# Which queue loads V and the weights, and where one residual stands: the end of a transformer block with product-key experts

## The chip, the cores and the metric

The kernel runs on one core of a Trainium2 chip. Its time is the device time of one execution in microseconds (us); the kernel before takes 1620.83 us, the median of three runs (1620.69 to 1621.18). The engines are TensorE (PE in the profile; PEld is its weight load), VectorE (DVE), ScalarE (ACT), GpSimd (POOL) and SyncE (SP, which only issues DMAs here).

## What is computed

One block over 512 tokens of width 1024: attention and a convolution branch, then a product-key expert layer (PEER) with 16384 single-neuron experts. The change lies in this last layer:

```
def peer(xn, w_pq, sub_keys, u, v):
    ...
    eidx = jnp.take_along_axis(cidx, pos, axis=-1)      # 8 heads x 16 experts per token
    g = jax.nn.softmax(best, axis=-1)
    ...
        ue = jnp.take(u, it, axis=0)
        act = jax.nn.gelu(jnp.einsum("td,tkd->tk", xt, ue), approximate=False) * gt
        ve = jnp.take(v, it, axis=0)
        return jnp.einsum("tk,tkd->td", act, ve)
...
    h = h + gate2 * peer(n2, w_pq[l], sub_keys[l], peer_u[l], peer_v[l])
return rms_norm(h, g_final)
```

## The kernel before

**Two ways to do the experts.** For the last 336 of the 512 tokens (and 352 columns with padding) nothing is gathered: the kernel computes all 16384 experts densely, in 128 blocks of 128 experts, and multiplies by a weight matrix that is zero where an expert was not chosen. For the first 176 tokens it gathers rows: POOL fetches 176 x 2 groups of 128 rows of U and V by indirect DMA, and VectorE makes dot products (`dot`) and weighted sums (`add_row`) of them, about three between two dense blocks.

**A dense block o.** TensorE computes the hidden values (`hidden`, line 874, 24 matmuls) from U and the tokens; ScalarE takes the gelu (line 1304); VectorE multiplies by the weights `graw` (line 1821, "weighing"); TensorE multiplies by V and adds into PSUM (`output`, line 944, 18 matmuls). The operands are split into a rounded part and a rest: ScalarE rounds U (`round_u`, line 1181), V (line 1310) and the weighted hidden values A (line 1318), VectorE makes the rests (lines 1807, 1824, 1827). Of every four blocks one ("early", 32 in all) has had its hidden values computed in an earlier stage; the other 96 are "late". The blocks run in eight turns (`dense_turn`) of 16 (`BODY`); turns of one form are a hardware loop.

**The stage before it.** The weight matrix is built in `piece` by ScalarE from one-hot products of TensorE and is written to HBM (`gmat`) in eleven pieces of 2 MB by SyncE's queue; semaphores `piece_out[0]` and `piece_out[1]` count the writes. It comes back in `graw`, which has two buffers of eight blocks' weights.

**Loads.** Each engine works through its own queue in order, and a wait holds all that stands behind it. SyncE loads U (512 KB a block, two buffers `uraw`), V (1 MB for two blocks, two buffers `vraw`) and the weights (three parts, 512, 512 and 384 KB, for eight blocks), in an order written out in `load_turn`: `load_v` waits for VectorE's rest of V two blocks earlier (`vlo_ready`), `load_g` for the weighing (`a_ready`), `load_u` for the rest of U (`ulo_ready`). In the first turn the two waits on `piece_out` stand in this queue ahead of the first such V load. ScalarE's queue holds, for block d of a turn: `round_u` of the next late block, the gelu, the rounding of V, the rounding of A. POOL waits for `piece_out` too, ahead of its first row fetch.

**The end.** Of the last two blocks (126 and 127) TensorE interleaves the outputs by row block of tokens and signals each (`last_two`). VectorE's order there is: weighing of block 126, `residual(0)` (gate times the gathered tokens' sum, plus h; it needs nothing of TensorE), weighing of block 127, `norm(0)`, `residual(1)`, then `residual(b)` and `norm(b - 1)`. A `norm` waits for ScalarE's `deviation` (square, a table load where it is the first, and root), which waits for the residual's sum.

Of the kernel before, what the change touches and what calls it, by code (L numbers as in the profile page):

```python
# [88 lines left out]
def build(nc, stream, wada, skT, xT, cols, rows, biasd, identd, puT, pu, pv, gmat, hsave, out):  # L89
# [4 lines left out]
    with ExitStack() as ctx:  # L94
# [256 lines left out]
        def stored(k):  # L351

            return 16 * sum(1 for q in range(FIRST, k) if q % PRING == k % PRING)
# [12 lines left out]
        def _(sp):  # L366
# [101 lines left out]
                                     ).then_inc(v_here[e], 16)  # L468


            def load_v(g, e):
                sp.wait_ge(vlo_ready, g * BODY + 2 * e + 2)
                sp.dma_start(vraw[:, e % 2, :, :],
                             pv[bass.ds((g * BODY + 2 * e) * P, 2 * P), :].rearrange("(a p) f -> p a f", p=P)
                             ).then_inc(v_here[e % 2], 16)

            def load_g(g, q, part):
                sp.wait_ge(a_ready, g * BODY + q * GRUN)
                h = slice(4 * part, min(4 * part + 4, FILLED))
                sp.dma_start(graw[:, (q + 1) % 2, h, :, :].rearrange("p h a t -> p h (a t)"),  # L480
                             gmat[FIRST:PIECES, :, bass.ds((g * BODY + q * GRUN) * HT, GRUN * HT)][h].rearrange("h p f -> p h f")
                             ).then_inc(g_here[(q + 1) % 2], 16)

            def load_turn(g, last=False, first=False):
                i = 0
                for e in range(BODY // 2):
                    if last and e == 7:
                        sp.wait_ge(a_ready, XT)
                        sp.dma_start(g2row, hsave[:, TB * D:(TB + 1) * D]).then_inc(h_here, 16)
                        sp.dma_start(gfin, rows[:, HEADS:HEADS + D]).then_inc(h_here, 16)  # L490
                    if last and 2 <= e < 2 + TB:
                        sp.dma_start(h_tok[:, e - 2, :], hsave[:, (e - 2) * D:(e - 1) * D]).then_inc(h_here, 16)
                    if first and e == 2:
                        for k in range(PRING):
                            sp.wait_ge(piece_out[k], stored(PIECES + k))
                    if not (first and e < 2):
                        load_v(g, e)
                    if 2 <= e < 5:
                        load_g(g, 1, e - 2)
                    if e >= 5 and not last:  # L500
                        load_g(g, 2, e - 5)
                    for _ in range(1 if e % 2 else 2):
                        if not (last and i >= LATE - 2):
                            sp.wait_ge(ulo_ready, g * LATE + i + 1)
                            load_u(g * LATE + (EARLY + 2 + i), i % 2)
                        i += 1
            sp.wait_ge(ulo_early, EARLY - GAP + 1)
            load_turn(0, first=True)
            with sp.Fori(1, TURNS - 1) as g:
                load_turn(g)  # L510

            for e in range(2):
# [480 lines left out]
        def _(act):  # L993
# [295 lines left out]
                act.wait_ge(y_sq, b + 1)  # L1289
                f(sstd[:, b:b + 1], ssum[:, b:b + 1], ACT.Sqrt, bias=eps[:, 0:1], scale=1.0 / D).then_inc(y_std, 1)  # L1290

            def dense_turn(g, last=False, weigh=False):
                for d in range(BODY):
                    o = g * BODY + d
                    nxt = d + 1
                    if nxt % EVERY != EVERY - 1 and not (last and nxt == BODY):
                        i = nxt - nxt // EVERY
                        round_u(g * LATE + (EARLY + i), i % 2, g * (LATE // 2) + (EARLY + i) // 2)
                    if d % EVERY != EVERY - 1:
                        i = d - d // EVERY  # L1300
                        act.wait_ge(u_done, g * LATE + (EARLY + i + 1 + 2))
                        before = 3 if d % EVERY < 2 else 2
                        act.wait_ge(alo_ready, o + (1 + 3 - before))
                        f(gel[:, i % 2, :], ps[:, 6 + i % 2, 0:ET], ACT.Gelu).then_inc(gel_ready, 1)  # L1304
                    act.wait_ge(v_here[d // 2 % 2], g * (BODY * 4) + (d // 4 + 1) * 16)
                    if last and d == BODY - 1:
                        act.wait_ge(u_done, XT + 2)
                    else:
                        act.wait_ge(v_done, o + 1)
                    f(Vl[:, 0, :] if last and d == BODY - 1 else Vs[:, d % 2, 0, :], vraw[:, d // 2 % 2, d % 2, :], ACT.Copy).then_inc(vhi_ready, 1)  # L1310
                    if d % EVERY == EVERY - 1:
                        act_t = early[:, bass.ds(g * (BODY // EVERY) + d // EVERY, 1), :].rearrange("p a t -> p (a t)")
                    else:
                        act_t = gel[:, (d - d // EVERY) % 2, :]
                    if last and d == BODY - 1:
                        f(Al[:, :, 0:XB], ident[:, 0:2 * XB].rearrange("p (w t) -> p w t", w=2), ACT.Copy, scale=0.0)
                    act.wait_ge(a_ready, o + (1 + 8))
                    f(Al[:, 0, XB:DT] if last and d == BODY - 1 else As[:, d % 2, 0, XB:DT], act_t, ACT.Copy).then_inc(ahi_ready, 1)  # L1318
                    if weigh and d == UB % BODY:
                        act.wait_ge(row_used, NROWS)  # L1320
                        f(dots[:, :], dots[:, :], ACT.Gelu).then_inc(gelu_ready, 1)

            with act.Fori(0, UB // BODY) as g:
                dense_turn(g)
            dense_turn(UB // BODY, weigh=True)
            with act.Fori(UB // BODY + 1, TURNS - 1) as g:
# [7 lines left out]
        def _(dve):  # L1334
# [551 lines left out]
            for g in range(TURNS):  # L1886
                for d in range(BODY):
                    o, nxt = g * BODY + d, d + 1
                    if nxt % EVERY != EVERY - 1 and o + 1 < XT:
                        i = nxt - nxt // EVERY  # L1890
                        rest_u(g * LATE + (EARLY + i), i % 2)
                    weigh(g, d)
                    if 2 <= o < UB:
                        for r in range(NROWS * (o - 2) // (UB - 2), NROWS * (o - 1) // (UB - 2)):
                            dot(r)
                    if o == UB:
                        row_weights()
                    if UB <= o < VE:
                        for r in range(NROWS * (o - UB) // (VE - UB), NROWS * (o - UB + 1) // (VE - UB)):
                            add_row(r)  # L1900
                    if o == XT - 3:
                        dve.wait_ge(row_used, 2 * NROWS)
                        step(v.tensor_tensor(acc[:, 0, :], acc[:, 0, :], acc[:, 1, :], ALU.add))
                        dve.wait_ge(h_here, 16 * (TB + 2))
                    if o == XT - 2:
                        residual(0)
            norm(0)
            residual(1)
            for b in range(2, TB):
                residual(b)  # L1910
                norm(b - 1)
# [59 lines left out]
```

## Time and profile before

| | |
|---|---|
| median of three runs | 1620.83 us |
| the profiled execution | 1621.11 us, its span 1619.3 us |
| TensorE busy | 1577.6 us |
| VectorE busy | 1403.3 us |
| ScalarE busy | 639.1 us |
| dense stage, first output block to last late hidden block | 720 to 1593 us |
| TensorE's granted clock, mean | 0.986 |

The span is the profiler's, from the first to the last instruction; the execution's time has some 1.8 us around it. Busy time adds up the durations of instructions. DMA issues, waits and register instructions are not counted as busy. A granted clock of 1.00 is 2.4 GHz, 0.50 is 1.2 GHz. "Idle before <- releaser" is the time in which an engine had nothing to run, and what ended it.

### The profile page before, as it was taken

Reading aid. Unit: us, or ns where it says so; the run is one execution under the profiler, and the core shown is the slowest. Engines: PE = TensorE matmul, PEld = TensorE weight load, DVE = VectorE, ACT = ScalarE, POOL = GpSimd, SP = SyncE. Lnnn points to the kernel's source line nnn. Section 1 sums busy time; section 2 is a strip of 40 time slices with the busy share of each in tenths; the row PEclk is TensorE's granted clock in tenths of the full one; section 3 lists DMA queues with packets and bytes.
Section 4 is the critical chain, followed back from the end, with each engine's and each line's share of the span. In section 5 each row is a group of like instructions: output and inputs, shape, how many; then the busy total and the mean of one; then the engine's idle time right before and its main releaser. Section 6 shows DMA issues by size and latency. Waiting matters only on the chain.

```text
span 1619.3 us, 23816 instructions
## 1 busy us (share of the span) xinstructions
PE 1577.6 (97%) x7929; PEld 1299.9 (80%) x7929; DVE 1403.3 (87%) x2781; ACT 639.1 (39%) x951; POOL 625.4 (39%) x531
## 2 busy tenths in 40 slices
PE   6999999999999999999999999999999999999997
PEld 4877764675557899998888888888888888888885
DVE  6788877764999999979898998989999998989786
ACT  3334654241112666653333333333333333333243
POOL 0000000001555600016555665656555677767510
PEclk7999999989999999999999999999999999999999
DMA  9432215542211356489999999999999999999981
GB/s 374 179 114 79 79 52 185 229 158 78 91 72 54 123 190 216 189 314 400 402 382 389 395 381 394 385 394 393 350 394 363 378 368 386 362 378 361 402 291 52
DMA packets 127851, 436.11 MB, mean 269 GB/s; under 512 B 12832, under 2 KB 35360, under 8 KB 122016
## 3 DMA queue, kind: packets, MB, share of 16 engines
q1 hardware_dynamic: 74112, 247.92, 41.0%
q0 software_dynamic: 52224, 184.62, 29.5%
q10 hardware_dynamic: 1440, 2.62, 0.4%
q8 instruction: 40, 0.66, 0.2%
q14 instruction: 35, 0.29, 0.1%
HBM read 407.29 MB, written 27.79 MB: 269 GB/s over the span
## 4 chain that ended last, share of the span: by engine, by line
PE 77%; DVE 15%; DMA 4%; issue 2%; ACT 1%; POOL 0%; SPq 0%; DVEq 0%; ACTq 0%; POOLq 0%
PE ps L944 27%; PE ps L874 25%; PE ps L656 10%; PE ps L647 6%; PE ps L932 3%; PE ps L801 3%; DMA graw<-gmat 1%; DVE att L1663 1%; DMA big<-wada 1%; DVE att L1674 1%; DVE Us L1807 1%; DVE big L1661 1%; DVE Vs L1824 1%; DVE low L1836 1%; DVE big L1679 1%
## 5 line engine op out<-in xcount | busy, mean ns | idle before, releaser
L944 PE MATMUL ps<-Vs,As 128*128 128x512 f32 x2286 | 536.0, 390 | 1.0 <-DVE As L1827 1.0
L944 PEld LDWEIGHTS ps<-Vs,As 128*128 128x128 f32 x2286 | 426.3, 188 | 84.6 <-DVE As L1827 1.3
L874 PE MATMUL ps<-xs,Us 128*128 128x336 f32 x2832 | 461.0, 318 | 4.5 <-DVE Us L1807 3.2
L874 PEld LDWEIGHTS ps<-xs,Us 128*128 128x128 f32 x2832 | 441.3, 188 | 21.3 <-issue 9.1
L585 POOL DMA_INDIRECT big<-pv,islot x176 | 257.0, 1460 | 139.0 <-DVE low L1866 45.5
L1304 ACT ACTIVATE big<-ps 128x352 f32<-128x352 f32 x96 | 44.6, 465 | 335.2 <-PE ps L874 335.2
L1824 DVE TENSOR_TENSOR Vs<-big,Vs 128x1024 fp32r<-128x1024 f32 x127 | 155.3, 1223 | 16.9 <-ACT Vs L1310 16.9
L647 PE MATMUL ps<-big 128*128 128x512 f32 (+1 forms) x416 | 160.0, 543 | 0.0
L1866 DVE SCALAR_TENSOR_TENSOR low<-big,low 128x1024 f32<-128x1024 f32 x128 | 157.0, 1280 | 0.0
L1310 ACT ACTIVATE Vs<-big 128x1024 fp32r<-128x1024 f32 x127 | 134.0, 1055 | 41.8 <-PE ps L944 40.3
L585 POOL DMA_INDIRECT low<-pu,islot x88 | 118.5, 1346 | 72.9 <-DVE colv L1836 54.3
L533 POOL TENSOR_TENSOR xs<-big,xs 128x336 fp32r<-128x336 f32 x8 | 6.9, 888 | 360.4 <-ACT xs L1162 360.4
L585 POOL DMA_INDIRECT big<-pu,islot x88 | 111.1, 1263 | 72.6 <-DVE colv L1836 38.4
L647 PEld LDWEIGHTS ps<-big 128*128 128x128 f32 x416 | 78.9, 193 | 72.4 <-issue 57.4
L1181 ACT ACTIVATE Us<-big 128x1024 fp32r<-128x1024 f32 x118 | 124.0, 1051 | 15.7 <-DMA big<-puT 15.5
L1318 ACT ACTIVATE As<-big 128x352 fp32r<-128x352 f32 x127 | 63.0, 496 | 168.8 <-DVE big L1821 168.8
L1821 DVE TENSOR_TENSOR big<-big,graw 128x352 f32<-128x352 f32 x128 | 66.9, 523 | 67.5 <-ACT big L1304 54.5
L1807 DVE TENSOR_TENSOR Us<-big,Us 128x1024 fp32r<-128x1024 f32 x95 | 116.1, 1222 | 7.4 <-ACT Us L1181 7.4
L576 POOL COPY islot<-eidx 128x8 int32 (+1 forms) x44 | 36.9, 838 | 177.8 <-DMA gmat<-big 155.4
L656 PE MATMUL ps<-ahi,whi 128*128 128x512 f32 x240 | 96.5, 402 | 3.3 <-DVE alo L1386 3.3
L656 PE MATMUL ps<-ahi,wlo 128*128 128x512 f32 x240 | 94.5, 394 | 0.0
L656 PE MATMUL ps<-alo,whi 128*128 128x512 f32 x240 | 94.4, 393 | 0.0
(245 smaller groups left out, 2103.0 us busy)
## 6 DMA issues: line engine op xcount, KB each, us to landing
big<-puT SPq DMA_DIRECT2D x128, 512.0 KB, 6.4
big<-pv SPq DMA_DIRECT2D x64, 1024.0 KB, 10.4
big<-stream SPq DMA_DIRECT2D x31, 1024.0 KB, 4.9
gmat<-big SPq DMA_DIRECT2D x11, 2048.0 KB, 7.2
graw<-gmat SPq DMA_DIRECT2D x30, 512.0 KB, 15.1
low<-wada SPq DMA_DIRECT2D x28, 512.0 KB, 5.6
work<-wada SPq DMA_DIRECT2D x12, 512.0 KB, 4.6
graw<-gmat SPq DMA_DIRECT2D x15, 384.0 KB, 15.7
```

The lines of the kernel that those rows point to most:

```text
L585: nc.gpsimd.indirect_dma_start(out=places[r % ROWBUF], out_offset=None, in_=table, in_offset=bass.IndirectOffsetOnAxis(ap=islot[:, half, s ...
L647: mm = nc.tensor.matmul(o, lhs(k), rhs(k), start=(k == 0), stop=(k == count - 1))
L656: mm = nc.tensor.matmul(o, w, a[:, k, :], start=(k == 0 and w is hi and a is ahi), stop=(k == KT - 1 and w is lo))
L874: mm = nc.tensor.matmul(ps[:, 6 + e, DEAD:ET], a, xs[:, b, k, :], start=(k == 0 and a is hi and b == 0), stop=(k == KT - 1 and a is lo))
L944: mm = nc.tensor.matmul(ps[:, 2 * b + half, :], a, v_parts[:, w, half * T:(half + 1) * T], start=(opens and a is hi and w == 0), stop=(las ...
L1181: f(Us[:, e, 0, :], uraw[:, e, :], ACT.Copy).then_inc(uhi_ready, 1)
L1310: f(Vl[:, 0, :] if last and d == BODY - 1 else Vs[:, d % 2, 0, :], vraw[:, d // 2 % 2, d % 2, :], ACT.Copy).then_inc(vhi_ready, 1)
L1318: f(Al[:, 0, XB:DT] if last and d == BODY - 1 else As[:, d % 2, 0, XB:DT], act_t, ACT.Copy).then_inc(ahi_ready, 1)
L1807: v.tensor_tensor(Us[:, e, 1, :], uraw[:, e, :], Us[:, e, 0, :].bitcast(f32), ALU.subtract).then_inc(ulo_ready, 1)
L1821: v.tensor_tensor(ga, ga, graw[:, (d // GRUN + 1) % 2, :, d % GRUN, :], ALU.mult).then_inc(a_ready, 1)
L1824: v.tensor_tensor(V[:, 1, :], vraw[:, d // 2 % 2, d % 2, :], V[:, 0, :].bitcast(f32), ALU.subtract).then_inc(vlo_ready, 1)
L1866: i = v.scalar_tensor_tensor(acc[:, r % 2, :], src, w, acc[:, r % 2, :], ALU.mult, ALU.add)
```

## The change

SyncE's queue keeps only the U loads. The V loads go to ScalarE's queue, at the top of each even block, and load V for two blocks ahead; the first of the first turn is left out (SyncE loads both buffers earlier), the last of the last turn too. The weight loads go to ScalarE's queue behind the rounding of A of blocks 7, 0 and 1 of each eight. ScalarE's first turn is written out apart, and begins with the two waits on `piece_out` and one weight load. On VectorE, `residual(0)` moves behind the weighing of block 127 and `residual(1)` ahead of `norm(0)`.

```
-            def load_v(g, e):
-                sp.wait_ge(vlo_ready, g * BODY + 2 * e + 2)
-                sp.dma_start(vraw[:, e % 2, :, :],
...
-            def load_g(g, q, part):
-                sp.wait_ge(a_ready, g * BODY + q * GRUN)
...
             def load_turn(g, last=False):
...
-                    if first and e == 2:
-                        for k in range(PRING):
-                            sp.wait_ge(piece_out[k], stored(PIECES + k))
-                    if not (first and e < 2):
-                        load_v(g, e)
-                    if 2 <= e < 5:
-                        load_g(g, 1, e - 2)
-                    if e >= 5 and not last:
-                        load_g(g, 2, e - 5)
...
-            load_turn(0, first=True)
-            with sp.Fori(1, TURNS - 1) as g:
+            with sp.Fori(0, TURNS - 1) as g:
                 load_turn(g)
...
+            def load_g(o, part, e):
+                h = slice(4 * part, min(4 * part + 4, FILLED))
+                act.dma_start(graw[:, e, h, :, :].rearrange("p h a t -> p h (a t)"),
+                              gmat[FIRST:PIECES, :, bass.ds(o * HT, GRUN * HT)][h].rearrange("h p f -> p h f")
+                              ).then_inc(g_here[e], 16)
+
+            def dense_turn(g, last=False, weigh=False, first=False):
                 for d in range(BODY):
                     o = g * BODY + d
+                    if first and d == 0:
+                        for k in range(PRING):
+                            act.wait_ge(piece_out[k], stored(PIECES + k))
+                        load_g(o + 8, 0, 0)
+                    if d % 2 == 0 and not (first and d == 0) and not (last and d == BODY - 2):
+                        act.wait_ge(vlo_ready, o + (2 + 2))
+                        act.dma_start(vraw[:, (d // 2 + 1) % 2, :, :],
+                                      pv[bass.ds((o + 2) * P, 2 * P), :].rearrange("(a p) f -> p a f", p=P)
+                                      ).then_inc(v_here[(d // 2 + 1) % 2], 16)
                     nxt = d + 1
                     if nxt % EVERY != EVERY - 1 and not (last and nxt == BODY):
...
                     f(Al[:, 0, XB:DT] if last and d == BODY - 1 else As[:, d % 2, 0, XB:DT], act_t, ACT.Copy).then_inc(ahi_ready, 1)
+                    part = (d + 1) % GRUN
+                    if part < 3 and not (last and d >= GRUN - 1):
+                        load_g(o + (9 - part), part, 1 if GRUN - 1 <= d <= GRUN + 1 else 0)
...
-            with act.Fori(0, UB // BODY) as g:
+            dense_turn(0, first=True)
+            with act.Fori(1, UB // BODY) as g:
                 dense_turn(g)
...
-                    if o == XT - 2:
-                        residual(0)
+            residual(0)
+            residual(1)
             norm(0)
-            residual(1)
             for b in range(2, TB):
                 residual(b)
                 norm(b - 1)
```

## Rows read from the trace of the kernel before

**Rows 1.** The page, part 1: busy us, share of the span, instructions, by engine.

```profile
...
PE 1577.6 (97%) x7929; PEld 1299.9 (80%) x7929; DVE 1403.3 (87%) x2781; ACT 639.1 (39%) x951; POOL 625.4 (39%) x531
...
```

**Rows 2.** Stage window: busy us of each engine, TensorE's clock, DMA share, GB/s.

```profile
...
800.00:1580.00 780.00, 776.97 (x4045) 690.27 (x4044) 710.85 (x900) 282.73 (x395) 472.94 (x355) 1.00 0.99 376
...
```

**Rows 3.** The chain that ended last, 713 to 833 us: start, us, what.

```profile
...
713.24 7.70 DMA gmat<-big
...
747.68 1.14 DVE big L1836
...
749.96 0.44 DVE big L1821
750.39 1.15 DVE Vs L1824
...
751.97 22.89 DMA graw<-gmat
...
825.11 4.08 PE ps L944 x18
829.19 3.71 PE ps L874 x24
...
```

**Rows 4.** Timeline, 713 to 723 us: start, us, engine, line [idle before it, releaser].

```profile
...
713.91 1.06 ACT L1181 ACTIVATE Us<-big 128x1024 fp32r<-128x1024 f32 x1
...
716.40 3.94 PE L874 MATMUL ps<-xs,Us 128*128 128x336 f32 x24 [0.39 <-issue]
...
720.18 4.24 PE L944 MATMUL ps<-Vs,As 128*128 128x512 f32 x18
...
722.19 1.06 ACT L1181 ACTIVATE Us<-big 128x1024 fp32r<-128x1024 f32 x1 [4.26 <-DMA big<-puT]
...
```

**Rows 5.** DMAs on hsave by ScalarE's queue: ns of one issue, min/median/max.

```profile
...
L1200 ACTq DMA_DIRECT2D hsave<-ptsb x8: 343/346/362, 385.6 to 491.6; - x8
...
```

**Rows 6.** Timeline of the end, 1596 to 1612 us.

```profile
...
1596.36 1.22 DVE L1875 TENSOR_TENSOR big<-low,stats 128x1024 f32<-128x1024 f32 x1
...
1598.76 0.52 DVE L1821 TENSOR_TENSOR big<-big,graw 128x352 f32<-128x352 f32 x1
...
1599.71 1.04 ACT L1288 ACTIVATE low<-big 128x1024 f32<-128x1024 f32 x1
...
1600.90 2.89 PE L944 MATMUL ps<-Us,xs 128*128 128x512 f32 x6 [2.16 <-DVE xs L1827]
...
1602.48 0.16 DVE L1881 RECIPROCAL srstd<-sstd 128x1 f32<-128x1 f32 x1 [1.64 <-ACT sstd L1290]
...
1603.89 1.22 DVE L1875 TENSOR_TENSOR big<-ps,stats 128x1024 f32<-128x1024 f32 x1
...
1610.73 1.22 DVE L1875 TENSOR_TENSOR big<-ps,stats 128x1024 f32<-128x1024 f32 x1
...
```

**Rows 7.** Window behind TensorE's pause at the end; the column before DMA is its clock.

```profile
...
1600.90:1604.60 3.70, 3.70 (x9) 2.98 (x10) 2.08 (x3) 1.54 (x2) 0.00 (x0) 0.54 0.00 0
...
```

**Rows 8.** Timeline, ScalarE and TensorE, at waits between 765 and 1145 us.

```profile
...
770.22 1.06 ACT L1310 ACTIVATE Vs<-big 128x1024 fp32r<-128x1024 f32 x1 [1.41 <-DMA big<-pv]
...
777.10 4.37 PE L944 MATMUL ps<-Vs,As 128*128 128x512 f32 x18 [1.01 <-DVE As L1827]
...
781.67 3.97 PE L874 MATMUL ps<-xs,Us 128*128 128x336 f32 x24 [0.21 <-DVE Us L1807]
...
793.70 3.98 PE L874 MATMUL ps<-xs,Us 128*128 128x336 f32 x24
...
932.28 3.96 PE L874 MATMUL ps<-xs,Us 128*128 128x336 f32 x24 [0.84 <-DVE Us L1807]
...
1141.37 3.96 PE L874 MATMUL ps<-xs,Us 128*128 128x336 f32 x24 [0.95 <-DVE Us L1807]
...
```

**Rows 9.** The page, part 6: DMA issues, KB each, median us to landing.

```profile
...
big<-pv SPq DMA_DIRECT2D x64, 1024.0 KB, 10.4
...
graw<-gmat SPq DMA_DIRECT2D x30, 512.0 KB, 15.1
...
```

More of the change, by code:

```diff
@@ L468, in _, with load_turn @@
                                      ).then_inc(v_here[e], 16)
-            def load_v(g, e):
-                sp.wait_ge(vlo_ready, g * BODY + 2 * e + 2)
-                sp.dma_start(vraw[:, e % 2, :, :],
-                             pv[bass.ds((g * BODY + 2 * e) * P, 2 * P), :].rearrange("(a p) f -> p a f", p=P)
-                             ).then_inc(v_here[e % 2], 16)
-            def load_g(g, q, part):
-                sp.wait_ge(a_ready, g * BODY + q * GRUN)
[L479 to L484, printed above, removed]
+            def load_turn(g, last=False):
                 i = 0
@@ L1290, in deviation @@
                 f(sstd[:, b:b + 1], ssum[:, b:b + 1], ACT.Sqrt, bias=eps[:, 0:1], scale=1.0 / D).then_inc(y_std, 1)
-            def dense_turn(g, last=False, weigh=False):
+            def load_g(o, part, e):
[4 more added lines that the diff above has]
+            def dense_turn(g, last=False, weigh=False, first=False):
                 for d in range(BODY):
                     o = g * BODY + d
+                    if first and d == 0:
[7 more added lines that the diff above has]
+                                      ).then_inc(v_here[(d // 2 + 1) % 2], 16)
                     nxt = d + 1
```

## The prediction

> **What bounds the kernel now.** I read the page first, then the stage windows, then the chain, then instruction rows at the two places where the change alters an order. The page [rows 1] shows TensorE busy for 1577.6 of 1619.3 us. From 720 us on the dense blocks run; between 800 and 1580 us TensorE is busy 776.97 of 780.00 us at full clock, with VectorE busy for 91%, ScalarE for 36% and the DMA engines at a share of 0.99 [rows 2]. So this stage is worth what TensorE does not idle, and only little of that is left. The unit prices are the chain's own pieces: 24 hidden matmuls take 3.71 us, the 18 output matmuls of one block 4.08 us [rows 3]. ScalarE has much free time on average, but it works through one queue in order: what counts is whether something in that queue releases TensorE.
>
> **First part: the start of the dense stage.** Before, ScalarE reaches `dense_turn` at 713.91 and at once rounds U for the second late block; VectorE takes the rest; TensorE, done with the first late block at 716.01, starts the second at 716.40 after 0.39 us and the first output at 720.18 [rows 4]. The two waits on `piece_out` (all of gmat written) stood in SyncE's queue, and only V and G loads were behind them there. Now they are the first thing in ScalarE's first turn, ahead of `round_u`, the gelu, the V rounding and the A rounding. The last write of gmat is issued at 713.24 and lands 7.70 us later, at 720.94 [rows 3]. Its place in SyncE's queue, behind two V loads and ahead of the U loads, is unchanged, so I keep 720.94. Then comes one G issue. A hsave issue from ScalarE takes 0.35 us [rows 5], a G issue has one more dimension; SyncE's issues lie in the same order, so I take 0.45 us (bounds 0.35 and 0.6). `round_u` then starts at about 721.42 instead of 713.91: 7.5 us late. It is 1.05 us long and nothing covers it: TensorE has finished the first late block at 716.01, needs the rest of U for the second, and needs A and V from the same ScalarE queue for output 0. VectorE's work behind (rest of U, weighing) and POOL's row fetches, which wait for the same writes anyway, do not help. Term: **+7.5 us** (7.4 to 7.6).
>
> The idle stretch on TensorE has a second price, its clock. At the end of the program TensorE idles for 2.16 us before 1600.90 [rows 6], and after it the granted clock is 0.54 over 3.70 us, in which only 9 matmuls run [rows 7]: mostly the lower level, 1.2 GHz, where before the pause it was 2.4. The new pause, from 716.0 to about 723.9, is over three times as long. So the second late block runs at half speed for its first 3.7 us, does half of that work, and ends 1.85 us later than at full clock. Term: **+1.85 us**; bounds 0 (clock holds) and 3.7 (the whole block at half speed). The Trainium skill, "TensorE: Matmul & The Clock Gate", Part 1, says that the number of matmuls at half rate is not fixed for one kernel and gives 6, 11 or 14 of them; this trace's 9 agrees with that spread. By that page's counts the term would be about 1.3 to 3.0 us (an estimate from its figures at 0.21 us lost for each), and the sum about half a microsecond lower or 1.1 us higher.
>
> **Second part: V and G loads leave SyncE's queue.** Before, a V load that was free to go stood behind a U load waiting for VectorE's U rest, and G loads were issued between them. One G load of the first turn is issued at 751.97 and lands 22.89 us later [rows 3]; VectorE waits for it, and TensorE idles 1.01 us before 777.10 and again before 781.67 [rows 8]. Now the G parts of block 8 go out at block 0's start and behind blocks 0 and 1, that is at about 721, 725 and 733 us, for use after about 780. Even at 22.89 us all have landed by 756. From 720.18 to the end of the hidden block before 793.70 [rows 4, 8] TensorE has 11 outputs and 7 hidden blocks: 11 x 4.08 + 7 x 3.71 = 70.85 us, and takes 73.52, so 2.67 us are lost. The late G and the cold start of U (ScalarE waited 4.26 us for it until 722.19) make nearly all of it; I leave 0.3 us. Term: **-2.4 us** (0 if V or rows make a new wait of it, -2.7 at most).
>
> Later turns: TensorE's pauses are 0.84 us before 932.28 and 0.95 us before 1141.37 [rows 8], with some smaller ones. The first comes behind a block with four row dots on VectorE, the second behind the set-up of the row weights; neither is behind a G or a V load. They stay: 0 (bounds -2 to +3).
>
> What the issues cost: 61 V loads and 45 G loads at 0.35 to 0.5 us are some 45 us of ScalarE over 870 us, on an engine busy for 36%. Ahead of each V load ScalarE also waits for VectorE's rest of the previous V. On the chain a multiply by G takes 0.44, a V rest 1.15 and a row dot 1.14 us [rows 3]. The V rest ends 1.15 us behind the multiply, which is also what releases ScalarE's own A rounding; ScalarE rounds A meanwhile, issues V (0.4) and rounds U (1.05): about 2.6 us from the multiply, 3.1 with a G issue that overruns. VectorE wants that U only after the V rest, the A rest (as long as the multiply) and three rows: 1.15 + 0.44 + 3 x 1.14 = 5.0 us. So it is hidden by VectorE's row work, with 1.9 us to spare; where that cover is absent (the first two and the last six blocks) VectorE itself idles on TensorE. The gelu that follows waits for TensorE's hidden block anyway. Taken as 0. In SyncE's queue only U is left, each load going out as soon as its buffer is free; no pause of the later stage is tied to a U load, so nothing gets shorter by it.
>
> **Third part: the residual.** Before, `residual(0)` (from 1596.36) stood ahead of block 127's weighing, which began at 1598.76 [rows 6]. Now the weighing begins at 1596.36, its inputs being ready: its end moves from 1600.78 (1598.76 + 0.44 + 1.14 + 0.44) to 1598.38, 2.40 us earlier. TensorE was through with its earlier work at 1598.74, 2.16 us before 1600.90, so its pause shrinks from 2.16 to about 0.2 us and the low clock behind it goes as well. TensorE is then no longer what VectorE waits for. VectorE: residual(0) to 1600.87, residual(1) to 1603.27; ScalarE squares row block 0, loads the table and takes the root, 2.77 us from 1599.71 to the reciprocal at 1602.48 [rows 6]; begun at 1600.89 that is ready at 1603.66. norm(0), 1.41 us from that reciprocal to residual(1) at 1603.89, ends at 1605.07; residual(2) and norm(1) take 2.4 + 1.4 us, so residual(3) starts at 1608.87 instead of 1610.73. From there to the last norm and the output store nothing changes. Term: **-1.9 us** (-1.4 to -2.4). Of the 2.4 us, 0.5 are lost because both residuals now stand ahead of norm(0).
>
> **Sum.** 7.5 + 1.85 - 2.4 - 1.9 = +5.05 us. Against the profiled execution's 1621.11 us (span 1619.3 and 1.8 around it) this is 1626.2; the median of the runs shown is 0.3 below that execution, so I say **1625.9 us**, 0.31% slower. A measurement of this kernel tells about 0.2% (3.2 us) from no change.
>
> **The rivals.**
> *The gains make up for the wait (not slower).* The mechanism is SyncE's order: if later pauses too come from U, V or G being late, they go. TensorE's idle from 800 to 1580 is 3.03 us [rows 2]; losing all of it gives 5.05 - 3.0 = +2.0 us, 1622.8, within 0.2%. With the clock holding at the start as well it is 1621.0. It decides from 1.9 us of recovered idle. Against it: no transfer stands behind the two pauses shown. To come out faster by 0.2% needs that the wait at the start costs nothing, which would require another source for U's second block; I see none.
> *V comes late on ScalarE's queue (slower still).* V of blocks o+2 and o+3 goes out at the start of o and is wanted two blocks later, 2 x 4.08 + 1.5 x 3.71 = 13.7 us, less about 1 for the wait ahead of it. At each half turn a G load (15.1 us in the median) goes out just ahead of it; V alone took 10.4 [rows 9]. V behind G could take 15: 2.3 us late. ScalarE already waited 1.41 us for V once, until 770.22 [rows 8], with no pause of TensorE tied to it. If 0.7 us of each reached TensorE at 15 half turns: +10.5, 1636.4. For it: the DMA share is 0.99. Against it: U no longer stands between V and G. The Trainium skill, "DMA: Bandwidth & Descriptors", in its table of what to do and "Issuing engines are not separate DMA queues", says that loads issued from several engines share the same 16 DMA engines and only issue time is saved. No run yet shows a landing from ScalarE beside these; by that rule neither V nor G lands faster, which is what this rival needs.
> *The third stream slows the rows.* Rows landed in 8 to 9 us and have eight buffers; at three rows a block they have some 18 us, so this decides only beyond about 16 us of landing. It belongs to the same case.
>
> **How the numbers follow.** Forecast as added up: 0.74. Gains make up for it or the clock holds, within 0.2%: 0.12. Late V or rows: 0.09. Faster: 0.05. Range: low end 7.4 + 0 - 2.7 - 2.0 (half of the later idle and small ones) - 1.9 = +0.8 at the extreme; no more than one in ten lies below +1.8, so 1622.6. High end 7.6 + 3.7 - 1.2 - 1.4 = +8.7, 1629.5. The late-V case stays outside. Part of the forecast's own spread reaches under +3.2 us, so slower by over 0.2% gets 0.79, within 0.2% 0.15, faster 0.06.
>
> **What would show it.** ScalarE: nothing between the graw copy and about 721, with the wait put down to the DMA of gmat; TensorE: a pause of some 7.7 us before the second late block, clock near half for some 3.7 us, first output at about 729.5 instead of 720.18. VectorE: no wait for graw in the first turn. Tail: last output block from 1598.8 plus the shift, no low clock, one table load between residual(1) and norm(0). The prediction is wrong if TensorE's second late block starts before 721, if TensorE's idle between 800 and 1580 differs from 3.0 us by more than 2, or if ScalarE waits long for V behind the half turns.

## The result, and the profile after

The changed kernel takes 1625.86 us (median of 8 runs, 1625.14 to 1628.57); the kernel before, run beside it, 1620.68 (8 runs, 1620.15 to 1622.45). The ratio is 1.0036 with a 95% interval of 1.0027 to 1.0045: slower by 0.36%. Forecast was 1625.9 us. The profiled execution is one of the longer ones, 1628.41 us with a span of 1626.6, and that matters below.

First the start of the dense stage, which answers to [rows 4] (timeline: start, us, engine, line, [idle before it, what ended it]; line 1158 is before's 1181, 851 is 874, 921 is 944):

```profile
714.50 0.40 ACT L1256 ACTIVATE graw<-big 128x256 f32<-128x256 f32 x1
...
724.00 0.41 ACTq L1271 DMA_DIRECT2D graw<-gmat  x1
724.52 1.06 ACT L1158 ACTIVATE Us<-big 128x1024 fp32r<-128x1024 f32 x1 [9.61 <-DMA gmat<-big]
...
727.00 5.94 PE L851 MATMUL ps<-xs,Us 128*128 128x336 f32 x24 [10.03 <-issue]
...
732.78 4.24 PE L921 MATMUL ps<-Vs,As 128*128 128x512 f32 x18
```

ScalarE stands still between its graw copy and the landing of gmat, 9.61 us, and TensorE with it, 10.03 us. The write landed at 723.9, 9.7 us after its issue at 714.2, where before it took 7.70 [rows 3]. A second execution of the same kernel (`e8_changed_again`, below) has 7.66 us. Over the fourteen profiled executions of this document the write takes 7.3 to 9.8 us to land, 8.6 in the mean, and in this kernel all of that passes to TensorE.

The clock behind the pause, and the two stages of the middle (windows: us, busy us of PE, PEld, DVE, ACT, POOL; then TensorE's clock, DMA share, GB/s), for [rows 2, 7]:

```profile
727.00:731.40 4.40, 4.40 (x16) 4.40 (x17) 3.13 (x4) 1.55 (x2) 3.48 (x4) 0.50 0.90 293
731.50:734.00 2.50, 2.50 (x16) 2.31 (x15) 0.52 (x1) 1.02 (x2) 1.89 (x3) 1.00 0.94 315
...
740.00:1100.00 360.00, 359.17 (x1883) 321.57 (x1882) 331.53 (x510) 134.26 (x184) 220.76 (x176) 1.00 1.00 386
800.00:1580.00 780.00, 777.02 (x4048) 691.00 (x4047) 716.33 (x909) 286.28 (x394) 484.82 (x360) 1.00 0.98 377
```

After the pause TensorE has the lower level, 1.2 GHz, for 4.4 us: 16 matmuls start where some 28 would. In the middle it idles 2.98 us, as before (3.03).

The end, for [rows 6]:

```profile
1605.58 0.52 DVE L1817 TENSOR_TENSOR big<-big,graw 128x352 f32<-128x352 f32 x1
...
1607.79 1.58 PE L921 MATMUL ps<-Us,xs 128*128 128x512 f32 x6
...
1611.27 1.28 ACT L1267 ACT_TABLE_LOAD   x1
...
1612.89 0.16 DVE L1877 RECIPROCAL srstd<-sstd 128x1 f32<-128x1 f32 x1 [0.43 <-ACT sstd L1267]
...
1618.07 1.22 DVE L1871 TENSOR_TENSOR big<-ps,stats 128x1024 f32<-128x1024 f32 x1
```

Block 127's weighing follows block 126's at once, its matmuls run at full clock (6 in 1.58 us instead of 2.89), and VectorE has 0.43 us to wait for the table load.

To compare kernels whose starts differ, cut each profiled execution at four instructions of TensorE: the start of the first late block; output 0; the hidden block behind 11 outputs (793.70 before, [rows 8]); and the last piece of 24 output matmuls (1593.14 before, 1602.35 after). The four lengths in us, the last one to the end of the span, which a page gives to 0.1 us, so that the last column is good to some 0.05:

| profiled execution | start | first turn | middle | end | span |
|---|---|---|---|---|---|
| before | 8.14 | 73.52 | 799.44 | 26.16 | 1619.3 |
| changed | 19.79 | 70.83 | 798.74 | 24.25 | 1626.6 |
| e8, changed again | 17.11 | 70.86 | 798.75 | 24.24 | 1621.9 |
| e2, residual alone | 8.13 | 73.89 | 799.40 | 24.22 | 1617.6 |
| e3, wait alone | 17.29 | 70.82 | 799.60 | 26.19 | 1625.2 |
| e4, pause filled | 16.53 | 70.82 | 798.75 | 24.24 | 1622.4 |
| e1, waits behind | 8.08 | 82.47 | 799.03 | 24.28 | 1626.7 |
| e5, spread | 8.08 | 74.78 | 803.82 | 24.25 | 1622.9 |
| e6, G in bursts | 8.08 | 84.77 | 838.06 | 24.24 | 1666.1 |
| e7, table ahead | 8.08 | 72.51 | 801.87 | 23.77 | 1617.8 |
| e9, even rows | 8.07 | 73.97 | 800.88 | 23.73 | 1619.9 |
| e10, G stays | 8.09 | 75.08 | 798.69 | 24.26 | 1617.1 |
| e11, interleaved | 8.09 | 73.68 | 798.67 | 24.23 | 1616.1 |
| e12, together | 8.10 | 72.90 | 798.61 | 23.79 | 1616.0 |

What precedes the first late block is not touched by any of these and lies between 710.9 and 713.3 us.

### The profile page after: what moved, and what is told of

Its sections match the earlier page's. It is cut to its first block, busy times and chain, and to the rows that moved or that the text cites. A ratio compares the mean times of both kernels' runs of the same rounds, so it can differ in the third digit from the quotient of the medians.

```text
span 1626.6 us, 23744 instructions
## 1 busy us (share of the span) xinstructions
PE 1576.0 (97%) x7929; PEld 1301.2 (80%) x7929; DVE 1403.3 (86%) x2781; ACT 642.8 (40%) x951; POOL 631.3 (39%) x531
## 4 chain that ended last, share of the span: by engine, by line
PE 78%; DVE 15%; issue 4%; ACT 2%; DMA 1%; SPq 0%; DVEq 0%; ACTq 0%
PE ps L921 27%; PE ps L851 26%; PE ps L633 10%; PE ps L624 6%; PE ps L909 3%; PE ps L778 3%; DVE att L1659 1%; DVE low L1832 1%; DMA big<-wada 1%; DVE att L1670 1%; DVE Vs L1820 1%; DVE big L1657 1%; DVE big L1675 1%; DVE Us L1803 1%; DVE low L1636 1%
```

## The experiments

Each kernel was timed in alternation with the kernel before (five rounds, three for e6), in three groups; the kernel before came out at 1620.97 us (33 runs; e1 to e4), 1621.51 (28; e5 to e8) and 1621.08 (33; e9 to e12). Single runs of one kernel spread over some 4 to 9 us there, so differences under about 1.5 us are read in the profiles alone, of which there is one for each row of the table. e2 and e3 are edits of the kernel before, the others of the changed kernel, so that all but e3 have the residuals' new order.

**e1: the waits behind block 1.**

```
-                    if first and d == 0:
-                        for k in range(PRING):
-                            act.wait_ge(piece_out[k], stored(PIECES + k))
-                        load_g(o + 8, 0, 0)
...
+                    if first and d < 2:
+                        if d == 1:
+                            for k in range(PRING):
+                                act.wait_ge(piece_out[k], stored(PIECES + k))
+                            for q in range(3):
+                                load_g(GRUN, q, 0)
...
```

> The kernel of the change, but in ScalarE's first turn the two waits on piece_out and the three weight loads of that turn stand behind block 1 instead of ahead of block 0. If the wait ahead of round_u is the whole loss, the pause of TensorE before the second late block is gone (0.4 us as before), its clock stays at 2.4 GHz, and the time falls by 7.5 + 1.9 = 9.4 us against the changed kernel, to about 1616.3, which is 4.3 us faster than before. Rival (the loads on ScalarE's queue or the new order of the residuals cost something themselves): less than 6 us of it comes back and the time stays above 1619.

Measured: 1627.61 us (12 runs), 1.0031 of before (1.0018 to 1.0043); four runs near 1622, eight between 1626.3 and 1629.7. The expectation of 1616.3 failed. The pause at the start is gone (start 8.08), and another has come (first turn 82.47). The profile of this kernel:

```profile
725.79 1.55 ACTq L1271 DMA_DIRECT2D graw<-gmat  x3
...
727.38 3.73 ACTq L1280 DMA_DIRECT2D big<-pv  x1
...
754.95 1.06 ACT L1298 ACTIVATE Vs<-big 128x1024 fp32r<-128x1024 f32 x1 [11.53 <-DMA big<-pv]
...
757.75 6.49 PE L921 MATMUL ps<-Vs,As 128*128 128x512 f32 x18 [7.02 <-DVE As L1825]
```

V for block 4 was issued right behind three weight loads, while POOL began its row fetches. Its issue alone held ScalarE for 3.73 us, and ScalarE had it 27.6 us later (754.95). This is the prediction's second rival, which its half turns never showed in the changed kernel.

**e2: the third part alone**, the last piece of the change's diff (the residuals on VectorE) on the kernel before.

> The kernel before with the third part alone (residual(0) behind block 127's weighing, residual(1) ahead of norm(0)). Theory: residual(3) starts 1.9 us earlier, TensorE's pause before its last output blocks shrinks from 2.16 to about 0.2 us and the clock stays up: 1618.8, 1.9 us below before. Rival (the end is set by the stores or by norm(0), which now waits for the table load): within 0.5 us of before.

Measured: 1619.18 us (11 runs), ratio 0.9989 (0.9980 to 0.9998), 1.8 us below before. The end takes 24.22 us instead of 26.16; middle and start are before's. In its profile residual(3) starts 15.72 us behind the last piece of 24 matmuls, where before it was 17.59:

```profile
1593.38 5.60 PE L944 MATMUL ps<-Vs,As 128*128 128x512 f32 x24
...
1598.82 1.57 PE L944 MATMUL ps<-Us,xs 128*128 128x512 f32 x6
...
1609.10 1.22 DVE L1875 TENSOR_TENSOR big<-ps,stats 128x1024 f32<-128x1024 f32 x1
```

**e3: the wait alone**, on the kernel before.

```
+            def dense_turn(g, last=False, weigh=False, first=False):
...
+                    if first and d == 0:
+                        for k in range(PRING):
+                            act.wait_ge(piece_out[k], stored(PIECES + k))
...
+            dense_turn(0, first=True)
+            with act.Fori(1, UB // BODY) as g:
```

> The kernel before with nothing but the two waits on piece_out put ahead of block 0 in ScalarE's queue too; no load is moved. Theory: this alone makes the pause before the second late block (from 716.0 to about 723.4), its half clock, and 7.1 + 1.9 less about 0.6 for the cold start of U that it hides: +8.4 us, about 1629. Rival (the pause comes from the weight load issued on ScalarE or from other traffic): under +3 us.

Measured: 1627.06 us (9 runs), ratio 1.0035 (1.0025 to 1.0044), 6.1 us above before instead of 8.4. The start is as expected, +9.15 us (9.0 expected). What was not expected is the first turn: 70.82 us, the changed kernel's to 0.01 us, and 2.70 less than before's, although every load still stands in SyncE's queue.

```profile
723.19 5.56 PE L874 MATMUL ps<-xs,Us 128*128 128x336 f32 x24 [7.91 <-issue]
728.59 4.24 PE L944 MATMUL ps<-Vs,As 128*128 128x512 f32 x18
```

So the pause by itself is enough for the first turn's gain.

**e4: the pause filled**, on the changed kernel; nothing is left out, and the matmuls' result is discarded.

```
             pe.wait_ge(g_taken, BUILT + 4)
+            for q in range(46):
+                nc.tensor.matmul(ps[:, 5, 0:ET - DEAD], xs[:, 0, q % KT, 0:P], xs[:, 0, q % KT, :],
+                                 start=True, stop=True)
             dense_turn(0, first=True)
```

> The changed kernel with 46 matmuls of 336 columns more on TensorE, into a bank not in use, ahead of block 0: 46 x 0.154 = 7.1 us of work laid into the pause; their result is discarded. Theory: the pause's second price is the clock. The granted clock stays at 1.0, the second late block takes 3.8 us instead of 5.8, and the time falls by about 1.9 us against the changed kernel, to about 1624. Rival (what follows the pause waits for ScalarE and VectorE, so the half clock is hidden): no change, 1625.9.

Measured: 1625.79 us (11 runs, 1622.60 to 1631.37), ratio 1.0029 (1.0020 to 1.0039). The times don't show the 1.9 us. Set beside e8, as e8's expectation asks, they even lie the other way: +4.8 us against before here, +4.0 there. The landing of gmat spreads single runs by more than the term, but whether the added matmuls cost something of their own was not tested. The profile shows the clock:

```profile
715.87 7.04 PE L965 MATMUL ps<-xs 128*128 128x336 f32 x46
724.77 3.98 PE L851 MATMUL ps<-xs,Us 128*128 128x336 f32 x24 [1.86 <-DVE Us L1806]
728.59 4.24 PE L921 MATMUL ps<-Vs,As 128*128 128x512 f32 x18
```

From the second late block to output 0 it is 3.82 us at full clock, against 5.78 in the changed kernel and 5.48 in its second execution. So the low clock costs 1.7 to 2.0 us at the start. That nothing behind the start takes it back is read from the table (same first turn, middle and end); the medians don't confirm it.

**e5: the waits behind block 2, the weight loads of the first turn one by one.** The waits and the load ahead of block 0 are taken out as in e1.

```
...
+                    if first and d < GRUN - 1:
+                        if d == 2:
+                            for k in range(PRING):
+                                act.wait_ge(piece_out[k], stored(PIECES + k))
+                        if 2 <= d <= 4:
+                            load_g(GRUN, d - 2, 0)
...
```

> As the first experiment, but the three weight loads of the first turn go out one by one behind blocks 2, 3 and 4, the V loads of blocks 4 and 6 ahead of them; the waits on piece_out stand behind block 2. In the first experiment V for block 4, issued behind three weight loads, held ScalarE 3.7 us at its issue and arrived 27.6 us later, and TensorE paused 7.0 us. Theory: the wait ahead of round_u costs 9.4 us and late V ate that gain; with V ahead neither pause is left: about 1616.5, 9.4 us below the changed kernel and 4 below before. Rival (ScalarE's queue is late with V in the first turn in any order, since the rows start there): V waits stay, 1620 or more.

Measured: 1621.55 us (12 runs), ratio 1.0005 (0.9996 to 1.0013). The edit is not quite what the expectation says: V for block 4 goes out ahead of the weights (727.65 us), but V for block 6 (740.94) behind two of the three loads and ahead of the last. No pause at the start, and yet only 4 us less than the changed kernel (1625.48 in this group) instead of 9.4. ScalarE's waits for V from 712 to 1620 us in the profile of e5 (total us, times, longest):

```profile
ACT Vs L1298 <- DMA big<-pv: 22.9, 7, 5.4
```

The same row of the changed kernel:

```profile
ACT Vs L1302 <- DMA big<-pv: 5.0, 3, 2.4
```

And the window of the first 40 us, of e5 and then of the changed kernel:

```profile
720.00:760.00 40.00, 38.22 (x193) 34.17 (x192) 29.01 (x44) 13.71 (x20) 26.79 (x22) 0.96 0.93 352
```

```profile
720.00:760.00 40.00, 33.00 (x167) 30.23 (x168) 24.96 (x36) 13.94 (x19) 19.44 (x17) 0.87 0.88 322
```

Both issue V and weights in the same order from block 7 on. With the pause the DMA engines have less to do in these 40 us (share 0.88, 322 GB/s) and V is hardly late afterwards; without it, V is late up to about block 50. Another cost shows in front of the third late block: ScalarE waits 5.9 us for the load of U, which stands behind the last write of gmat, and TensorE pauses 1.78 us. The pause at the start had hidden this too.

**e6: weights in bursts.** On e5, from block 7 on:

```
-                    elif part < 3 and not (last and d >= GRUN - 1):
-                        load_g(o + (9 - part), part, 1 if GRUN - 1 <= d <= GRUN + 1 else 0)
+                    elif part == 0 and not (last and d >= GRUN - 1):
+                        for q in range(3):
+                            load_g(o + 9, q, 1 if d == GRUN - 1 else 0)
```

> The kernel of e5_spread, but in all later turns the three weight loads of each eight blocks go out together behind block 7 or 15, just ahead of a V load, instead of one behind each of three blocks. It prices the prediction's second rival, V late behind weights. Theory (V has some 13 us and each 0.5 MB of weights ahead of it takes 5 us or more): V waits of 3 to 8 us at each of 15 half turns, 2 to 6 us of each on TensorE, 1650 to 1700. Rival (margin is ample, late V is a matter of the first turn's row burst alone): within 2 us of e5_spread.

Measured: 1665.11 us (4 runs), ratio 1.0267 (1.0234 to 1.0299), 44 us above e5. The middle is 34 us longer than e5's and the first turn 10. Three of its rows: ScalarE's waits for V, TensorE's longest sum, and one issue of V on ScalarE:

```profile
ACT Vs L1298 <- DMA big<-pv: 35.8, 10, 9.6
...
PE ps L921 <- DVE As L1826: 28.4, 8, 8.9
...
833.34 5.06 ACTq L1280 DMA_DIRECT2D big<-pv  x1
```

The burst costs in two ways. V behind three weight loads is late whether or not the rows have just started. And the issue of such a V load itself holds ScalarE, as in e1: nine of them take 1.2 to 5.1 us each, and all of ScalarE's issues from 712 us on take 70 us where e5's take 41. `round_u` stands behind them (behind the issue shown TensorE pauses 1.88 us before 841.07, for the rest of U). How the 44 us divide between the two was not tested. The time lies in the expected range, with this second cause not expected.

**e7: the table load ahead**, on e5: `f(sstd[:, TB - 1:TB], eps[:, 0:1], ACT.Sqrt)` ahead of the deviations.

> The kernel of e5_spread with one small root on ScalarE behind its last A rounding, so that the table load (1.28 us) runs before the first deviation. VectorE waits 0.43 us for it ahead of norm(0) in the changed kernel: 0.4 us less in the tail, seen in the profile as no wait before the first reciprocal; too little for the times to tell. Rival (a second table load appears later, squares and roots being in different tables): +1.3 us per row block of tokens.

Measured: 1620.84 us (12 runs), ratio 0.9996 (0.9987 to 1.0006). The end is 23.77 us instead of 24.25; there is one table load, at 1598.32, and no second. The rest of the difference to e5 in the profile lies in the first turn and the middle, where the two kernels are the same: so much (4.2 us) do executions of this form differ by V and U alone.

**e8: the changed kernel again.**

> The changed kernel itself, unaltered, beside the others on one chip. 1625.9, with a wider spread than before, since the landing of the last write of gmat (7.7 us after its issue in the trace of before, 9.8 in that of the changed kernel) now passes to the end. Where the experiment with the filled pause is 1.9 us below it, the clock term stands.

Measured: 1625.48 us (10 runs), ratio 1.0025 (1.0016 to 1.0034).

```profile
722.57 5.64 PE L851 MATMUL ps<-xs,Us 128*128 128x336 f32 x24 [7.66 <-issue]
728.05 4.28 PE L921 MATMUL ps<-Vs,As 128*128 128x512 f32 x18
```

Here the pause is 7.66 us and the start 17.11, +8.97 against before: this is the execution that the forecast described. Its median is no higher than e4's, so the times leave e4's question open, as said there.

**e9: even rows**, `UB = 62` on e7.

> The kernel of e7_table_ahead with UB = 62 instead of 60: the 176 row dots are spread over 60 blocks instead of 58 (2.93 a block instead of 3.03), the row sums over 60 instead of 62. Theory that has formed: between 740 and 1100 us the DMA engines are at a share of 1.00 and some 390 GB/s in every kernel so far, so what the first turn's burst of row fetches put behind stays behind, and V (on either queue) is late for several turns; the pause of the changed kernel let the engines catch up. Then 3% less row traffic up to block 60 lets them catch up without a pause: V waits of 18 us fall below 8, and the time falls from 1620.8 to about 1618. Also no block has four dots, so the pause of 1.03 us near 933 goes. Rival (V is late because it stands behind weights in ScalarE's queue): V waits stay near 18 us and only the 1 us goes.

Measured: 1620.38 us (11 runs), ratio 0.9996 (0.9987 to 1.0005). V waits are 15.0 us in six times where e7 had 18.0 in five; the first turn and the middle together are 0.5 us longer than e7's. The pause near 933 is gone, but the one behind the set-up of the row weights has grown from 0.96 and 0.72 to 2.23 us. The theory that bandwidth alone makes V late is not borne out: the expected fall of the V waits below 8 us and of the time to 1618 did not come.

**e10: V moved, weights not.** The changed kernel with `load_g` and the waits on `piece_out` back in SyncE's queue, where they were.

> The changed kernel with V on ScalarE's queue, but the weight loads and the two waits on piece_out in SyncE's queue as before (among the U loads). There is no wait ahead of round_u, so no pause of 7.7 us. It tells whether V is late for want of bandwidth or for standing behind weights. Bandwidth theory: somebody is late all the same, U and G on SyncE's queue or V on ScalarE's; 1619 to 1621.5, like e5_spread. Queue rival: V waits go and the time is about 1616.5.

Measured: 1618.90 us (11 runs), ratio 0.9990 (0.9981 to 0.9999). ScalarE never waits for V, TensorE's middle is 798.69 us, and VectorE never waits for weights. The waits are what the queue rival said and the bandwidth theory denied; the time lies between the two. The price is in the first turn, 75.08 us: U's second load again (6.3 us of waiting, a pause of 2.17 us, and low clock from 1.0 us into the block behind it).

**e11: weights interleaved with V**, on e5:

```
-                    if first and d < GRUN - 1:
+                    if first and d < GRUN:
...
+                    elif d % GRUN in (0, 2, 4) and not (last and d >= GRUN):
+                        load_g(o + (GRUN - d % GRUN), d % GRUN // 2, d // GRUN)
```

> The kernel of e5_spread with each weight load of the later turns behind blocks 0, 2 and 4 of each eight, so that every V load has at most one weight load, two blocks old, ahead of it, instead of two in the last block and a half. Same bytes, same queue. Queue theory: V waits fall from 23 us to a few and TensorE's pauses near 806, 864 and 976 go: about 1619. Bandwidth theory: smaller V waits, since the burst is spread, but the rest of the first turn's backlog shows as late U, V or G: at most 1.5 us better than e5_spread.

Measured: 1618.16 us (11 runs), ratio 0.9986 (0.9977 to 0.9995). The interval lies wholly below e5's. The same bytes in the same queue as e5, and V waits fall from 22.9 us to this:

```profile
ACT Vs L1298 <- DMA big<-pv: 1.3, 1, 1.3
```

The window from 740 to 1100 us shows the DMA engines as full as ever:

```profile
740.00:1100.00 360.00, 358.50 (x1879) 320.58 (x1879) 331.64 (x510) 133.57 (x182) 220.39 (x177) 1.00 1.02 393
```

The middle is 798.67 us, 5.15 less than e5's. The edit moves the weight loads behind V, spreads them and issues them one to three blocks later; which of the three it takes was not tested apart.

**e12: together**, e11 with the table load ahead and `UB = 62`.

> All that helped in theory: e5_spread with the interleaved weight loads, the table load ahead, and UB = 62. If both theories hold in part, no V wait over 1 us is left, no pause of TensorE beyond the two behind the set-up of the row weights, and the second late U load (4 to 6 us of waiting, landing behind the last write of gmat) remains: about 1617, 4 us below before and 9 below the changed kernel.

Measured: 1618.37 us (11 runs), ratio 0.9986 (0.9977 to 0.9995): like e11 and 1.4 us above the expectation. V waits are 1.0 us, and U's second load remains (4.9 us).

e11 and e12 beat both kernels: 0.14% below before, and some 7 us below the changed kernel. By their intervals they, e2 and e10 can't be told apart from each other. So no run here shows that moving the loads gains anything beyond what the residual's new place gives by itself (e2); what it gains in the middle, 0.7 us, is seen in profiles only.

## Why the prediction was right, step by step

**The wait at the start: right.** Forecast +7.5 us; e8's pause is 7.66 us against 0.39 before, that is +7.3, e3's 7.91 is +7.5. In the profiled execution of the result it is +9.6, because the write landed later. The forecast took the landing as fixed at 7.70 us and bounded the term by 7.4 to 7.6; the fourteen landings, 7.3 to 9.8 us, show that this bound was too narrow. The G issue took 0.41 us (0.45 assumed).

**The clock: right in the profiles.** Forecast +1.85 us; 1.6 (e3), 1.7 (e8) and 2.0 us measured, and e4's profile shows that it goes when TensorE has work in the pause; the medians don't show it. The low clock lasts 3.6 us of the second late block in e3, 3.7 in e8 and 4.4 in the changed kernel's first profile, with 13, 13 and 16 matmuls. The Trainium skill ("TensorE: Matmul & The Clock Gate", Part 1) gives 6, 11 or 14 matmuls and says that the number varies; that it varies these runs show too, and 16 is beyond the page's three. The prediction's estimate from that page took 0.21 us for each, which is what a matmul of 512 columns loses at the end; those of 336 columns here start every 0.28 us instead of 0.15 and lose 0.13, so that the page's counts give 0.8 to 1.8 us (an estimate).

**The loads: the size right, the reason wrong.** Forecast -2.4 us for the first turn, because V and weights no longer stand behind U. Measured -2.69. But e3 has -2.70 with all loads in SyncE's queue, and where the loads are moved and the pause taken away (e5, e7, e9 to e12) the first turn takes 72.5 to 75.1 us, between 1.0 less and 1.6 more than before. So the gain comes from the pause. How it does so is read from the profiles and was not tested apart: the last write of gmat and the first U loads land while TensorE stands, and the row fetches, which start 2.1 us behind output 0 before (722.28 and 720.18), start 7.5 us ahead of it in the changed kernel (725.26 and 732.78). From 740 to 760 us the DMA engines' share is then 0.86 (e3) and 0.89 (changed, e8), where it is 1.03 before and in e5, e7 and e11. But e4, where TensorE works through most of the pause, has 0.97 there and the same first turn of 70.82 us, so this share by itself doesn't explain the gain. It is part of the wait's price, which is then 7.3 + 1.7 - 2.7 = 6.3 us; e3, the wait alone, measured 6.1.

**The middle: 0 forecast, -0.7 measured** (799.44 to 798.75, in both executions of the changed kernel, in e4, e10 and e11, and not in e3). It is the moved loads' only gain of their own that these runs show, and it is there only where V is in time.

**ScalarE's queue: right, with a cover that the forecast didn't name.** Issues and waits ahead of `round_u` cost TensorE nothing (62 V loads, not 61, and 45 weight loads, 0.38 us each, 41 us in all). Late V, the second rival, did not come (V waits 5.0 and 6.1 us, no pause of TensorE with them), but not for the reason given, that V has margin enough: without the pause the same order has V late by 15 to 23 us in all (e5, e7, e9), and in bursts it costs 44 us, in part by the issues themselves (e6). What decides is where the weight loads stand beside V in one queue while the engines are full: e11 changes only that, e10 takes them out of the queue, and in both the waits go. The Trainium skill ("DMA: Bandwidth & Descriptors", "Issuing engines are not separate DMA queues") says that issuing from several engines saves issue time alone. In what the engines move these runs agree with it, 386 GB/s from 740 to 1100 us after and 391 before; but what waits behind what is set by the queue: with e5's order the middle is 800.9 to 803.8 us (e5, e7, e9), with e11's 798.7. And ScalarE's issue time is no longer small where an issue is held, 3.73 us in e1 and up to 5.06 in e6.

**The residual: right.** Forecast -1.9 us, with residual(3) 1.86 earlier (measured 1.87); the end is 1.9 us shorter in the changed kernel, e8 and e2, and e2 alone is 1.8 faster by the median.

**The sum.** With e8's profile 8.97 - 2.66 - 0.69 - 1.92 = +3.7 us, with the result's own execution 11.65 - 2.69 - 0.70 - 1.91 = +6.35. The medians lie between (+5.2 and +4.0 in two groups). Each term is near its measured size, but that the forecast meets the first median to 0.1 us is in part luck. e8's write landed 8.56 us behind the start of the first late block, 0.34 sooner than in the trace that the forecast used (8.90); with that landing the measured sum would be about +4.1 us (an estimate), 1.0 below the forecast, for the 0.3 and 0.7 us that the loads gained beyond it. Against this stands a landing that is later by 0.9 us in the mean than the one assumed. One bound was added up amiss: the low end of the range takes -1.9 us for the residual, whose own bound is -2.4, so that the extreme is +0.3 and not +0.8; the measured time lies far from either.

**What was wrong was what taking the wait away would bring.** Read as it stands, the sum says that it gives back 7.5 + 1.85 = 9.35 us. e5 got 4 us, e1 nothing; e11, with the weights' places changed as well, 7.

**U's second load.** It is issued right behind the last write of gmat, and in the kernels without the pause TensorE's pause before the third late block, 0 to 2.2 us, goes with the landing of that write. POOL waits for the same write, so the first row of its work tells of it; e7 and e10, from the start of the first late block:

```profile
711.57 3.99 PE L851 MATMUL ps<-xs,Us 128*128 128x336 f32 x24
720.80 0.19 POOL L553 COPY islot<-eidx 128x8 int32<-128x8 int32 x1 [155.46 <-DMA gmat<-big]
...
710.98 3.99 PE L866 MATMUL ps<-xs,Us 128*128 128x336 f32 x24
722.22 0.19 POOL L568 COPY islot<-eidx 128x8 int32<-128x8 int32 x1 [157.45 <-DMA gmat<-big]
```

Where POOL starts 9.1 to 9.2 us behind that start (before, e1, e7), the pause is at most 0.3 us; at 9.3 and 10.0 us (e11, e12) it is 1.3 and 0.8; at 10.7 to 11.2 us (e6, e9, e5, e2, e10) it is 1.6 to 2.2. So a late landing reaches TensorE in the kernels without the wait too. Part of it comes back there: e2's pause is 1.5 us longer than before's, its first turn only 0.4 us.

**Open:** why that write lands sooner or later from one execution to the next; moving U's load ahead of it was not tried.

## What to carry to other kernels

When waits move to another queue, look for what stands behind them there: a wait that was harmless among loads stopped TensorE, ahead of the rounding that feeds it. Before crediting a gain to the edit, put the edit's stall alone into the old kernel: here a pause of the compute engines hid late loads for 2.7 us, and what it hid came back when the pause was mended. Where the DMA engines are full, as here, put a load with a near deadline ahead of the loads with a far one, and spread these instead of sending them in a burst. When part of a change gains without the rest, as the residual did (e2), measure it alone before keeping the rest.

## What the runs showed of the hardware

A DMA issue on ScalarE takes 0.37 to 0.41 us as a rule. Right behind three weight loads in a row the issue of a V load took 3.73 us in e1 and 1.2 to 5.1 us nine times in e6, and ScalarE ran nothing else in that time.

The length of TensorE's pause alone does not tell the clock behind it. Behind 2.16 us (before) the granted clock was 0.54; behind 1.78 us (e5) and 2.17 us (e10) it was at the low level too, but only from 0.9 and 1.0 us into the next block. Behind 1.73 us (e9), 1.79 us (e2) and 1.86 us (e4) it stayed at 1.00, and so it did behind 2.23 us, before 1156.88 in e9 and before 1152.89 in e12.
